# Attention parts in another order: a GLA and gated-delta decoder step on one core

### What is the reference?

```
h   = rmsnorm(x) * (1 + scale) + shift          # scale, shift from a modulation by c ("ada")
proj = h @ w_in                                 # q, k, v, gates of both forms
GLA, 4 heads:  attn[t,s] = q[t] . (k[s] * exp(b[t] - b[s])), s <= t
               o = attn @ v + q exp(b) @ S;  S = S exp(b_last) + (k exp(b_last - b))^T v
GDN, 4 heads:  q, k, v from a convolution, q and k normalised to length 1
               m = strict_lower(beta * (k k^T) * L),  L = exp(gam[t] - gam[s])
               T = inverse(1 + m);  u = T (v beta);  w = T (k beta exp(gam))
               v_new = u - w S;  o = q exp(gam) S + (q k^T * L) v_new
x  += gate * ([rmsnorm(o_gla) * silu(g), rmsnorm(o_gdn) * silu(z)] @ w_out)
x  += gate * ffn(...)                           # layer 0 dense, layer 1 top-2 of 8 experts
```

### Which lines change?

No operation is added, apart from one square of the GDN outputs that becomes two pieces (prompt columns, then sample columns). The order changes:

- TensorE: the transposes of the values leave `gla_scores` as `gla_turn`, and the other form's steps go in between: `turn(i)` follows `gla_scores(i)` at once, `products(i)` stands ahead of `gla_scores(i + 1)`.
- ScalarE: the two copies of `gla_tokens` are separate; `turned_back` and the copy of the next tile's values stand ahead of `masks`.
- VectorE: `normalize` keeps the first of the decay arguments' three operations and the scaling of q and k; the other two become `decays`, behind `gla_carried`. The scaled values, the scaled keys and the preparation of level 0 are functions of their own; the last two stand behind the next tile's `gla_scored`.
- Inversion: `decayed` and `added` one level earlier each (levels 1 and 2, levels 2 and 4), the squares at level 3.
- Output stage: the prompt columns are squared after "do" 2; the low split of `AT_OUT[l] + 1` stands behind the low parts of the GDN heads; one modulation slice stands ahead of `heads_sum`.

```diff
--- before.py
+++ after.py
@@ -756,14 +756,18 @@
                 after(pe, "gcols", l, 1)
                 x = (1, 5)[l]
 
-                def gla_scores(i):
-
-                    (t0, nt), (_, GE, GKT, GKE, GQD) = TILES[i], GSET[i % 2]
+                def gla_turn(i):
+
+                    t0, nt = TILES[i]
                     if i:
                         after(pe, "gla_state", l, i)
                     for h in range(GH):
                         ins = pe.transpose(XB[0][0:nt, h * P:(h + 1) * P], v13[:, h, t0:t0 + nt], ident)
                     ins.then_inc(S("gla_tr"), 1)
+
+                def gla_scores(i):
+
+                    (t0, nt), (_, GE, GKT, GKE, GQD) = TILES[i], GSET[i % 2]
                     after(pe, "gla_ops", l, i + 1)
                     if i:
                         after(pe, "gla_o", l, i)
@@ -970,23 +974,26 @@
                         after(pe, "gla_sstate", l, 2)
                         heads_sum(("heads", 2 * l + 1), QK)
 
+                gla_turn(0)
                 gla_scores(0)
+                turn(0)
                 ada(x, 0)
-                turn(0)
+                gla_values(0)
                 ada(x, 1)
-                gla_values(0)
+                turn_back(0)
+                gla_turn(1)
+                products(0)
                 ada(x, 2)
-                turn_back(0)
                 gla_scores(1)
+                turn(1)
                 ada(x, 3)
-                products(0)
+                gla_values(1)
                 ada(x, 4)
-                turn(1)
-                gla_values(1)
                 turn_back(1)
-                gla_scores(2)
+                gla_turn(2)
                 products(1)
                 ada(x, 5)
+                gla_scores(2)
                 turn(2)
                 gla_sample_values(0)
                 gla_sample_values(1)
@@ -1010,9 +1017,10 @@
                 new_values(2)
                 after(pe, "do", l, 2)
                 outputs(2)
+                ada((3, 6)[l], 0)
                 after(pe, "do", l, 3)
                 heads_sum(("heads", 2 * l + 2), w(4 * TL, TL))
-                ada((3, 6)[l], 0, 1, 2)
+                ada((3, 6)[l], 1, 2)
                 heads_spread(("heads", 2 * l + 2))
 
 
@@ -1419,11 +1427,15 @@
 
                 x = (1, 5)[l]
 
-                def gla_tokens(i):
+                def gla_value_tokens(i):
 
                     nt = TILES[i][1]
                     after(ac, "gla_tr", l, i + 1)
                     act(GVT[0:nt, :], XB[0][0:nt, :], ACT.Copy).then_inc(S("gla_tok"), 1)
+
+                def gla_key_tokens(i):
+
+                    nt = TILES[i][1]
                     after(ac, "gla_ktr", l, i + 1)
                     act(GKDT[0:nt, :], XB[1][0:nt, 0:256], ACT.Copy).then_inc(S("gla_tok"), 1)
 
@@ -1499,25 +1511,28 @@
                     after(ac, "do_mm", l, i + 1)
                     act(hT[:, GH:, t0:t0 + nt], v3(NB[2][:, 0:4 * nt], 4), ACT.Copy).then_inc(S("do"), 1)
 
-                gla_tokens(0)
+                gla_value_tokens(0)
+                gla_key_tokens(0)
                 exponentials(1)
                 squares_qk(0)
                 gla_result(0)
+                turned_back(0)
+                gla_value_tokens(1)
                 masks(0)
-                turned_back(0)
-                gla_tokens(1)
+                gla_key_tokens(1)
                 row_decay(0)
                 exponentials(2)
                 squares_qk(1)
                 gla_result(1)
+                turned_back(1)
+                gla_value_tokens(2)
                 masks(1)
-                turned_back(1)
-                gla_tokens(2)
+                gla_key_tokens(2)
                 row_decay(1)
                 squares_qk(2)
                 gla_result(2)
+                turned_back(2)
                 masks(2)
-                turned_back(2)
                 row_decay(2)
                 invert(lambda v: ada_rows(x) if v == 0 else None)
                 rsqrt_seed(("heads", 2 * l + 1))
@@ -1948,9 +1963,8 @@
 
                 def normalize(i):
 
-                    (t0, nt), (DVB, DKB, DKD, DM, DMB, DT, DU, DY, DX) = TILES[i], DSET[i]
+                    nt, (DVB, DKB, DKD, DM, DMB, DT, DU, DY, DX) = TILES[i][1], DSET[i]
                     n4 = 4 * nt
-                    gc = gGC[0:nt, 4 * i:4 * i + 4]
 
                     after(ve, "dsq", l, 2 * i + 2)
                     SQQ, SQK = (DM, DMB) if i < 2 else (DT, DU)
@@ -1959,20 +1973,33 @@
                     do(ts(rv8[0:nt, :], rv8[0:nt, :], EPS, None, ALU.add), "var_qk")
 
                     after(ve, "drow", l, i + 1)
-                    nu, nl = (cbf("neg_u"), cbf("neg_l")) if i < 2 else (cbf("neg_us", TS), cbf("neg_ls", TS))
-                    dx, dy = v3(DX[0:nt, 0:n4], 4), v3(DY[0:nt, 0:n4], 4)
-                    do(tt(dy, v3(NB[3][0:nt, 0:n4], 4), last(gc, nt), ALU.subtract))
-                    do(tt(dx, dy, mid(nu, 4), ALU.add))
-                    do(tt(dy, mid(nl, 4), dy, ALU.subtract), "dlog")
+                    go(tt(v3(DY[0:nt, 0:n4], 4), v3(NB[3][0:nt, 0:n4], 4), last(gGC[0:nt, 4 * i:4 * i + 4], nt), ALU.subtract))
                     refine(("qk", 3 * l + i + 1), rs8[0:nt, :], rv8[0:nt, :], rt8[0:nt, :])
                     do(ts(rs8[0:nt, 0:4], rs8[0:nt, 0:4], NK ** -0.5, None, ALU.mult))
                     do(tt(v3(DT[0:nt, :], 4), v3(NB[0][0:nt, :], 4), last(rs8[0:nt, 0:4], NK), ALU.mult), "dqk")
                     do(tt(v3(DU[0:nt, :], 4), v3(NB[1][0:nt, :], 4), last(rs8[0:nt, 4:8], NK), ALU.mult), "dqk")
+
+                def decays(i):
+
+                    nt, DY, DX = TILES[i][1], DSET[i][7], DSET[i][8]
+                    n4 = 4 * nt
+                    nu, nl = (cbf("neg_u"), cbf("neg_l")) if i < 2 else (cbf("neg_us", TS), cbf("neg_ls", TS))
+                    dx, dy = v3(DX[0:nt, 0:n4], 4), v3(DY[0:nt, 0:n4], 4)
+                    do(tt(dx, dy, mid(nu, 4), ALU.add))
+                    do(tt(dy, mid(nl, 4), dy, ALU.subtract), "dlog")
+
+                def scaled_values(i):
+
+                    nt, DVB = TILES[i][1], DSET[i][0]
+                    after(ve, "dtr", l, 3 * i + 3)
+                    go(tt(v3(DVB[0:nt, :], 4), v3(NB[2][0:nt, :], 4), last(gBE[0:nt, 4 * i:4 * i + 4], NK), ALU.mult))
+
+                def scaled_keys(i):
+
+                    nt, DKB, DKD, DU = TILES[i][1], DSET[i][1], DSET[i][2], DSET[i][6]
                     kn = v3(DU[0:nt, :], 4)
                     go(tt(v3(DKD[0:nt, :], 4), kn, last(gDK[0:nt, 4 * i:4 * i + 4], NK), ALU.mult))
                     go(tt(v3(DKB[0:nt, :], 4), kn, last(gBG[0:nt, 4 * i:4 * i + 4], NK), ALU.mult))
-                    after(ve, "dtr", l, 3 * i + 3)
-                    go(tt(v3(DVB[0:nt, :], 4), v3(NB[2][0:nt, :], 4), last(gBE[0:nt, 4 * i:4 * i + 4], NK), ALU.mult))
 
                 def strict(i):
 
@@ -1986,6 +2013,11 @@
                     do(tt(m3, m3, last(gBE[0:nt, 4 * i:4 * i + 4], nt), ALU.mult))
                     after(ve, "dkk", l, 2 * i + 2)
                     do(tt(cv3[0:nt, 8:12, t0:t0 + nt], v3(NB[0][0:nt, 0:n4], 4), dx, ALU.mult), "dat")
+
+                def first_level(i):
+
+                    (t0, nt), (DMB, DT, DX) = TILES[i], (DSET[i][4], DSET[i][5], DSET[i][8])
+                    n4 = 4 * nt
                     after(ve, "dtb", l, 2 * i + 2)
                     for hs in range(2 if i < 2 else 1):
                         masked(i, hs, 0)
@@ -2051,33 +2083,46 @@
 
                 def beside(v):
 
-                    if v == 3:
-                        added(0)
                     if v < 4:
                         spread(v)
                     if v == 1:
                         ada_add(x)
-                    if v in (2, 3):
-                        decayed(v - 2)
-                    if v == 5:
+                        decayed(0)
+                    if v == 2:
+                        added(0)
+                        decayed(1)
+                    if v == 3:
+                        heads_square(tag1, o1, QK)
+                    if v == 4:
                         added(1)
-                        heads_square(tag1, o1, QK)
 
                 arguments(1)
                 gla_scored(0)
                 normalize(0)
                 gla_carried(0)
+                decays(0)
+                scaled_values(0)
                 operands(1)
                 strict(0)
                 arguments(2)
                 gla_scored(1)
+                scaled_keys(0)
+                first_level(0)
                 normalize(1)
                 gla_carried(1)
+                decays(1)
+                scaled_values(1)
                 operands(2)
                 strict(1)
                 gla_scored(2)
+                scaled_keys(1)
+                first_level(1)
                 normalize(2)
+                decays(2)
+                scaled_values(2)
+                scaled_keys(2)
                 strict(2)
+                first_level(2)
```

(8 more changed lines are left out.)

### Where does the old version spend its time?

How to read it: one execution, slowest core, us unless ns; L and a number is a source line. 1 busy time by engine, 2 the same in 40 slices (tenths; PEclk the granted TensorE clock), 3 DMA queues, 4 the chain that set the end, 5 groups by cost and what they waited for, 6 DMA issues and landing times.

```text
span 1976.3 us, 25119 instructions
## 1 busy us (share of the span) xinstructions
PE 1863.8 (94%) x10189; PEld 1544.1 (78%) x10189; DVE 1471.6 (74%) x1832; ACT 1100.7 (56%) x1098; POOL 14.3 (1%) x30
## 2 busy tenths in 40 slices
PE   5997899999999989788999999999999999999996
PEld 2995576899998967666887888888888888788874
DVE  2956748655448757577888889888888888888895
ACT  3754233433327633225667677776776767767673
POOL 0000000000000000000000000000000000000000
PEclk7997899999999987898999999999999999999998
DMA  9444354643466452126999999998998989999990
GB/s 375 153 153 173 114 190 152 254 150 116 132 214 260 138 202 78 64 75 260 363 339 354 336 352 348 333 364 328 353 350 336 359 332 345 353 337 354 345 358 33
DMA packets 92296, 505.30 MB, mean 256 GB/s; under 512 B 8112, under 2 KB 8272, under 8 KB 40848
## 3 DMA queue, kind: packets, MB, share of 16 engines
q1 hardware_dynamic: 89616, 488.29, 66.6%
q0 software_dynamic: 2560, 15.34, 2.1%
HBM read 494.88 MB, written 8.72 MB: 255 GB/s over the span
## 4 chain that ended last, share of the span: by engine, by line
PE 75%; DVE 17%; ACT 4%; issue 2%; DMA 1%; SPq 1%; POOL 0%; DVEq 0%; ACTq 0%; POOLq 0%
PE bank L646 72%; DVE wlo L458 5%; ACT whi L452 1%; DMA raw<-in_w_in 1%; DVE work L1792 1%; PE bank L1144 1%; DVE wscr L1947 1%; SPq L581 1%; ACT L1296 1%; ACT work L1296 1%; PE bank L883 1%; DVE wscr L2019 1%; DVE hT L1697 1%; DVE y_low L2233 1%; DVE work L1793 1%
## 5 line engine op out<-in xcount | busy, mean ns | idle before, releaser
L458 DVE TENSOR_TENSOR wlo<-raw,whi 128x2048 fp32r<-128x2048 f32 (+1 forms) x412 | 921.0, 2260 | 179.9 <-ACT whi L452 178.4
L452 ACT ACTIVATE whi<-raw 128x2048 fp32r<-128x2048 f32 (+1 forms) x412 | 760.9, 1889 | 83.4 <-PE bank L646 73.1
L646 PE MATMUL bank<-whi,hg_high 128*128 128x512 f32 x896 | 361.8, 404 | 1.5 <-DVE hg_low L2218 1.5
L646 PE MATMUL bank<-wlo,hg_high 128*128 128x512 f32 x896 | 355.7, 397 | 0.0
L646 PE MATMUL bank<-whi,hg_low 128*128 128x512 f32 x896 | 355.4, 397 | 0.0
L646 PE MATMUL bank<-hh,whi 128*128 128x320 f32 x944 | 296.9, 315 | 11.5 <-DVE hl L1709 6.6
L646 PE MATMUL bank<-hh,wlo 128*128 128x320 f32 x944 | 292.3, 310 | 0.0
L646 PE MATMUL bank<-hl,whi 128*128 128x320 f32 x944 | 292.2, 310 | 0.0
L1296 ACT ACTIVATE work<-bank 128x512 f32<-128x512 f32 (+5 forms) x193 | 88.6, 481 | 209.3 <-PE bank L646 186.9
L646 PEld LDWEIGHTS bank<-whi,hg_low 128*128 128x128 f32 x896 | 169.1, 189 | 41.1
L646 PEld LDWEIGHTS bank<-hh,whi 128*128 128x128 f32 x944 | 178.0, 189 | 28.0 <-issue 15.4
(11 more groups left out here) (277 smaller groups left out, 1917.9 us busy)
## 6 DMA issues: line engine op xcount, KB each, us to landing
raw<-in_moe SPq DMA_DIRECT2D x336, 1024.0 KB, 4.8
raw<-in_ada SPq DMA_DIRECT2D x56, 1024.0 KB, 5.4
raw<-in_w_in SPq DMA_DIRECT2D x30, 1024.0 KB, 6.9
raw<-in_gu SPq DMA_DIRECT2D x22, 1024.0 KB, 4.9
raw<-in_down SPq DMA_DIRECT2D x16, 704.0 KB, 4.0
raw<-in_w_out SPq DMA_DIRECT2D x8, 1024.0 KB, 4.8
work<-in_s_gdn POOLq DMA_DIRECT2D x2, 2048.0 KB, 11.5
out_gdn_s<-work POOLq DMA_DIRECT2D x2, 2048.0 KB, 9.4
```

The lines of the kernel that those rows point to most:

```text
L452: ac.activation(whi[:, part(n), 0:width(n)], raw[:, slot, 0:width(n)], ACT.Copy).then_inc(S("w_high"), 1)
L458: ve.tensor_tensor(wlo[:, slot, 0:width(n)], raw[:, slot, 0:width(n)], whi[:, part(n), 0:width(n)], ALU.subtract).then_inc(S("w_low"), 1)
L646: return pe.matmul(out, lhsT, rhs, start=start, stop=stop, **k)
```

### What were the times without the change?

| | |
|---|---|
| median of 3 runs | 1976.7 us (1974.83 to 1977.85) |
| span of the profiled execution | 1976.3 us, mean granted TensorE clock 0.964 |
| busy: PE, DVE, ACT, POOL | 1863.8 (94%), 1471.6 (74%), 1100.7 (56%), 14.3 (1%) us |
| attention part up to the inversion | 152.58 to 212.29 us in layer 0, 707.96 to 769.22 us in layer 1 |
| inversion | to 270.52 us in layer 0, to 825.60 us in layer 1 |
| output stage: first output product | 308.98 us, 863.60 us |

### Faster or slower?

The edit saved 1.8% of the run time.

| | before | after |
|---|---|---|
| median of 4 runs | 1976.18 us | 1940.84 us (1937.77 to 1942.3) |
| ratio | | 0.9822, 95% interval 0.981 to 0.9835 |
| span of the profiled execution | 1976.3 us | 1936.0 us |

The changed kernel is 35.3 us faster by the medians and 40.3 us by the two profiles: the one of after is its fastest run, 1937.77 us. The lines have moved: `strict` begins at L2011 (L1984 before), `dat` is L2015 (L1988), the first sum of squares L1971 (L1957), the update of the inversion L2051 (L2019), the values of the sample states L2146 (L2097), the helper of ScalarE L1304 (L1296).

What follows compares the result with a forecast made beforehand. In attention no engine is full: TensorE and VectorE wait for each other; TensorE fills the expert stage. Savings 9.0 + 8.0 + 10.1 + 14.3 + 0.3 = 41.7 us off 1976.7 give 1935.0 us (profile 1934.6), range 1926 to 1946.

Steps and rivals of the forecast that it cites:

- Part 1: Attention, turning, scaling and scores up to the third `strict`: new order saves 9.0 us in layer 0, 8.0 in layer 1.
- part 2: Inversion: state sums a level earlier, squares at level 3; saves 10.1 us in layer 0, 14.3 in layer 1.
- Part 3: Behind the inversion: weight split moved later, squares in pieces, slice ahead of head sums; saves 0.3 us in all.
- the added waits: VectorE up to the second `dat`: new waits at masks and scores, 1.9 us in layer 0, 2.7 in layer 1.
- Rival (c): ScalarE's masks come later than found, each `strict` waits as before, 17 us gain lost: 1952 us; chance 0.06.
- the tail from the second `dat` to the third `strict`: TensorE bounds this stretch in unchanged order, 14.4 us in layer 0, 16.1 in layer 1; earlier gains carry through.
- there again: Layer 0's small sample products: clock falls to 1.2 GHz, as at 205 to 206 us before.
- Rival (a): Clock stays at 2.4 GHz through both layers' sample products; third `strict` at about 201.5 us, total 1928 us; chance 0.13.
- (b): Inversion levels 4 to 6: clock stays low as long as now, costing 8 us after cover: 1943 us; chance 0.12.
- (d): Inversion: another wait holds TensorE at its sample state, so part 2 brings nothing: 1959 us; chance 0.04.
- Rival (e): Denser mix keeps the array at 1.2 GHz through both inversions, 66 us against 41.7: slower, 2001 us; chance 0.03.
- bounds 0 (the wait takes it all): Output stage: lower bound on Part 3's gain, TensorE's wait for sample values consuming it all; upper bound 4.4 us.

Runs made afterwards that it cites:

- experiment 3: Part 1 alone on the kernel before (new order up to the third tile): 1955.52 us, ratio 0.9898.
- experiment 7: Changed kernel with one modulation slice moved ahead of the third tile's turn, another into level 0 of the inversion: 1930.54 us, ratio 0.9771 to the kernel before.
- experiment 1: The changed kernel once more, with no edit: 1941.87 us, ratio 0.982 to the kernel before.
- experiment 2: The changed kernel with Part 3 undone: 1934.29 us, ratio 0.9794 to the kernel before.
- experiment 4: Part 2 alone on the kernel before (state sums and squares earlier in the inversion): 1952.54 us, ratio 0.988.
- experiment 10: Changed kernel with the two modulation slices moved as in experiment 7, but Part 3 undone: 1928.59 us, ratio 0.9756 to the kernel before.
- experiment 5: Part 3 alone on the kernel before: 1980.23 us, ratio 1.0024.
- experiment 9: The kernel of experiment 8 timed again, on one chip with experiment 10: 1927.86 us, ratio 0.9755 to the kernel before.
- experiment 6: Changed kernel with the low split of the second output weight moved behind the first sample values: 1934.52 us, ratio 0.9803 to the kernel before.
- experiment 8: Changed kernel with the edits of experiment 6 and experiment 7 together: 1926.46 us, ratio 0.9756 to the kernel before.

### Why the prediction held, and where it didn't

The forecast was 1935.0 us, with 1926 to 1946 as its range; the median is 1940.84. The profile forecast, 1934.6, stands against 1936.0, and that closeness is luck: the profile is the fastest of four runs, and in it errors of both signs cancel. Part 1 gave 3.0 us less than forecast in layer 0 and 4.0 us more in layer 1, part 2 0.7 us more, part 3 3.4 us less. The median is 5.8 us above the forecast. Part 3 explains some 4 us of it (a loss of 3.95 timed alone against a foretold gain of 0.3); the place of the clock in part 1 can explain the rest, which wasn't shown.

**Part 1: 17.0 forecast, 18.1 in the profile, 20.6 timed alone. The sum held, two terms in it did not.** 9.0 and 8.0 us were forecast for the layers; 6.05 and 12.04 came in this profile, so its near hit is luck, and 10.4 and 11.9 in the profile of part 1 alone. To the second `dat` the prediction had 9.0 and 8.0 us; the rows give (197.21 - 158.67) - (186.32 - 158.51) = 10.7 us in layer 0 and (752.46 - 714.05) - (727.24 - 699.32) = 10.5 us in layer 1 (starts of `dat`). Mis-sized were the added waits, 0.7 + 1.1 + 0.05 us in layer 0 and 2.7 in layer 1. None came: between 158.51 and 187 us VectorE has no idle time at all. TensorE in after, first tile:

```profile
162.18 1.38 PE L859 MATMUL bank<-cf,wscr 128*128 128x128 f32 x8 [1.26 <-DVE wscr L1979]
...
164.25 2.05 PE L646 MATMUL bank<-work 128*128 128x128 f32 x16 [0.23 <-ACT work L1304]
```

and ScalarE, the masks behind their table load:

```profile
164.70 1.28 ACT L1304 ACT_TABLE_LOAD   x1
165.99 1.15 ACT L1304 ACTIVATE wscr<-wscr 128x512 f32<-128x512 f32 x2
```

The masks were done at 167.14 us, not at 168.5, and the products took 2.05 us at full clock where the earlier trace rows had 2.86: I had carried the lower clock of before into a stretch that ran at the higher one. Rival (c), masks that hold `strict`, falls.

The second term is the tail from the second `dat` to the third `strict`, which I carried through unchanged. It took 206.08 - 186.32 = 19.8 us in layer 0 of the first profile (15.1 before), 15.0 in the second, and 15.2 and 15.4 in layer 1 (16.8 before). That TensorE is the bound there held in the main: moving two slices out of it (experiment 7) took 0.8 us off layer 0 and 1.9 off layer 1, and then ScalarE ended the wait. What failed is that I let the lower clock fall "there again" as if it had a fixed place. Experiment 1 shows that it has none: the third `strict` lies 4.8 us apart in two executions of one program. The 9.0 us forecast for layer 0 lie between the 6.05 of one and the 10.7 of the other. Rival (a) has the third `strict` at 201.5 us, which is a gain of 10.8 us in layer 0 and of 12.3 in layer 1 (its 12.4 is the figure of layer 1 only). That time came in experiment 1 (10.7 and 12.0) and in layer 1 of the first profile (12.0), but not by its mechanism: the clock fell ahead of the third `strict` in each of these stretches, at 194 us in layer 0 of experiment 1 and at 734.8 us in layer 1 of the first profile.

**Part 2: 24.4 forecast, 25.1 in the profile, 23.6 timed alone. Held, step by step.** 10.1 against 10.16 us and 14.3 against 14.99. In layer 0 the sum by TensorE's own work was the right one, since it is busy for 20.09 of 20.09 us there at clock 1.00. In layer 1, where I allowed 1 us for waits in turn, the list of TensorE's waits from 742 to 782 us in after, the inversion up to level 6, has one line, 1.1 us at level 0:

```profile
PE bank L894 <- DVE work L2015: 1.1, 1, 1.1
```

Before, 3.8 and 4.9 us stood there for the state sum and the squares. The levels cost the same with and without part 1. (Two sums of the prediction are slightly off and move nothing: 810.4 and 1 us more is 811.4 and not 811.2, and the loss in (e) adds up to 67 us, not 66.) Rivals (b) and (d) fall: no late level ran at the lower clock in after, and nothing else held the sample state. Rival (e) falls too: the clock was 1.00 through the inversion of layer 0, and in layer 1 it was low only until 748.5 us, the first 6 of the 39.5 us up to level 6.

**Part 3: +0.3 forecast, a loss of 3.1 in the profile and of 3.95 timed alone. Wrong in sign.** The wait itself was foretold, place, size and releaser. TensorE and VectorE in after:

```profile
296.99 1.21 PE L646 MATMUL bank<-work,wscr 32*128 32x512 f32 x4 [1.97 <-DVE work L2146]
```

```profile
294.06 2.28 DVE L458 TENSOR_TENSOR wlo<-raw,whi 128x2048 fp32r<-128x2048 f32 x1
296.26 0.68 DVE L2146 TENSOR_TENSOR work<-wscr,cf 64x512 f32<-64x512 f32 x1
```

2.0 us were foretold, 1.97 measured, in both layers, and the sample states begin as far behind level 6 as they did (45.0 us in layer 0, 45.1 before). The step that failed is the bound under it: "bounds 0 (the wait takes it all)". I put the price of the wait at its own length and looked for nothing behind it. Behind it stands the clock (windows of 1 us of after):

```profile
296.00:297.00 1.00, 0.01 (x1) 0.01 (x2) 1.00 (x3) 0.00 (x0) 0.00 (x0) 1.00 0.00 0
297.00:298.00 1.00, 1.00 (x4) 0.29 (x4) 1.00 (x1) 0.00 (x0) 0.00 (x0) 0.95 0.00 0
298.00:299.00 1.00, 1.00 (x5) 0.86 (x4) 0.96 (x3) 0.00 (x0) 0.00 (x0) 0.50 0.00 0
...
300.00:301.00 1.00, 1.00 (x6) 1.00 (x5) 0.93 (x4) 0.00 (x0) 0.00 (x0) 0.50 0.00 0
301.00:302.00 1.00, 1.00 (x7) 1.00 (x7) 0.03 (x1) 0.47 (x1) 0.00 (x0) 0.84 0.00 0
```

Behind the idle time TensorE is busy throughout, and the clock is low. What it lacks of 1.00 over these windows is 0.05 + 3 x 0.5 + 0.16 = 1.7 us of work (299 to 300 us is like its neighbours).

The whole loss lies behind the wait. From the first product of the sample states to the feed-forward part, layer 0 takes 37.27 to 37.29 us in the five kernels without part 3 (before and experiments 2, 3, 4 and 10), and 38.80, 38.82, 40.41 and 38.80 us in the four executions with the wait (after and experiments 1, 5 and 7). In layer 1, to the first expert product, it is 60.50 to 60.85 us without, and 62.13, 65.23, 61.45 and 60.57 us with the wait. The last of these shows what the price is. In layer 1 of experiment 7 TensorE waits as long as anywhere, but the clock stays at 1.00 behind it:

```profile
820.73 1.13 PE L646 MATMUL bank<-work,wscr 32*128 32x512 f32 x4 [1.97 <-DVE work L2147]
```

```profile
823.00:824.00 1.00, 1.00 (x9) 1.00 (x8) 0.97 (x3) 0.00 (x0) 0.00 (x0) 1.00 0.00 0
```

There the wait cost nothing, as the forecast had it. So the wait itself is covered, and the price is the clock behind it. The clock fell there in seven of the eight stretches with the wait and in none of the sixteen without it. An idle time is not the only thing that it follows: between level 6 and the sample states it fell in layer 0 of every kernel, in after from 280.8 to 284.3 us with TensorE busy in every window, and such falls make the sizes in layer 1 rough.

The last column of the table of all profiles says it too, as the sum of both layers: with the wait 190.35, 193.80, 192.55 and 190.39 us, mean 191.8; without part 3 187.26, 187.33, 188.00, 189.11 and 187.60, mean 187.9; with the split behind the first values 187.02, 186.23 and 186.41, mean 186.6. The first two means are 3.9 us apart, as the medians of part 3 alone and of the kernel before are. That these two agree so exactly is partly chance; the sign is not. By these means the repaired order keeps some 1.3 us of the 4.4 that its bound allowed. In layer 0 the sample state comes 1.5 us sooner in experiment 9 than in 10 (43.59 against 45.11 us from level 6), and by the feed-forward part that is gone (82.39 against 82.38): behind the sample states' first product the repaired kernels take 38.79 to 38.81 us with the clock at 1.00, and TensorE waits there twice for VectorE's residual `xT` (0.32 us each in experiment 9) and 0.87 us for its sum of squares. In after it has no wait for `xT` in that stretch, and 0.16 us for the sum.

The Trainium skill (TensorE: Matmul & The Clock Gate, Part 1: The HAM clock gate) says that the default state is the throttled one and that activity releases it. The output stage agrees in its sequence, 1.97 us idle and then 0.50, in seven of eight stretches, and the same products without that idle time ran at 1.00 (experiments 6, 8, 9 and 10). The sample products of layer 0 don't: there the clock fell with TensorE busy for the whole window. A wait of 2.1 us ends at 187.8 us in both executions, 0.9 us ahead of the fall in one and 6.2 us in the other; whether it has a part in the fall isn't shown.

**What stays open.** What sets the place of the fall in the sample products wasn't found; the two executions compared in experiment 1 have the same order and the same times up to it. Nor was it found why the clock stayed up in layer 1 of experiment 7. The 7.6 us between experiments 1 and 2 is more than the 3.9 us of part 3; the difference is of the size of the clock's scatter in part 1, but no run ties it to that.

### What carries over to other kernels?

An order of work that takes waits out of both engines gives what the waits hold, less what is late next: sum the remaining engine's own work in the stretch rather than the waits. A new wait of TensorE of some 2 us is not priced by its length: where the engine was busy before, the products behind it may run at 1.2 GHz for a few microseconds (seven times of eight here, 1.5 to 3.1 us in layer 0), so let the split or copy that nobody waits for stand behind the operation that TensorE reads next. Before a profile is read for a difference of a few microseconds, look at whether the granted clock fell at the same place in both.

### What did the hardware show that was not expected?

- One program, executed again with its instructions within 0.01 us of each other, had its clock fall to 1.2 GHz at 188.7 us in one execution and at 194 us in the other, with TensorE busy in both. 40 products of 64 columns took 8.71 and 5.33 us. Runs of the changed kernel lay between 1932.96 and 1944.07 us, those of part 1 alone, which has no wait in the output stage, between 1955.15 and 1956.92; but experiment 6, which has no such wait either, lay between 1930.55 and 1941.39, so the wait is not what spreads them.
- An idle time of 1.97 us in a stretch of dense products was followed by the lower clock, and not in the window of the idle time but in those behind it, when TensorE was busy again: 0.95, then 0.50 for three windows of 1 us, then 0.84. The same wait in layer 1 of experiment 7 was followed by 1.00 throughout, and cost nothing.
